# States of the sample tile read once and turned on TensorE; bf16 weights stored by SyncE; tokens loaded first

**Profiler page.** How to read it: one execution, slowest core, us unless ns; L and a number is a source line. 1 busy time by engine, 2 the same in 40 slices (tenths; PEclk the granted TensorE clock), 3 DMA queues, 4 the chain that set the end, 5 groups by cost and what they waited for, 6 DMA issues and landing times.

```text
span 2909.2 us, 63688 instructions; the slowest of 8 cores (2876.9 to 2909.2 us)
## 1 busy us (share of the span) xinstructions
PE 2341.0 (80%) x19460; PEld 1605.9 (55%) x19730; DVE 2078.8 (71%) x4601; ACT 1526.5 (52%) x3533; POOL 324.2 (11%) x587
## 2 busy tenths in 40 slices
PE   2457779898999898998999989999999899664334
PEld 1225556565666566666575656666666666432224
DVE  3337568888888888787887878888888878533435
ACT  2235446565656565655566656565666565431101
POOL 1001001010101010101010101010101010023220
PEclk9778899999999999999999999999999999785556
DMA  8767878567656665555666666665656555499886
GB/s 155 159 157 196 236 191 293 207 226 228 232 189 232 218 230 189 210 201 200 222 217 211 213 217 220 204 228 203 227 194 232 182 205 206 139 300 186 168 172 192
DMA packets 192159, 602.92 MB, mean 207 GB/s; under 512 B 36836, under 2 KB 113636, under 8 KB 131720
## 3 DMA queue, kind: packets, MB, share of 16 engines
q0 software_dynamic: 95840, 502.91, 55.5%
q1 hardware_dynamic: 95992, 95.94, 10.6%
HBM read 572.32 MB, written 70.39 MB: 221 GB/s over the span
## 4 chain that ended last, share of the span: by engine, by line
PE 38%; DMA 23%; DVE 23%; issue 10%; ACT 4%; DVEq 1%; SPq 1%; POOL 1%; ACTq 0%; another core or an unknown queue 0%; POOLq 0%
PE bank L601 16%; DMA wbf<-wbuf 10%; PE bank L693 6%; PE bank L666 3%; PE bank L684 3%; PE bank L855 3%; DMA sss<-hT 2%; DVE yt L1458 2%; DVE S L1475 2%; DVE Pt L1383 2%; DVE yt L1453 2%; DMA sss<-mT 2%; DMA sss<-xin 2%; DMA sss<-Sb 1%; DVE o L1395 1%
## 5 line engine op out<-in xcount | busy, mean ns | idle before, releaser
L601 PE MATMUL bank<-hT,wbuf 128*128 128x259 bf16 (+2 forms) x5504 | 720.1, 280 | 62.6 <-DVE k L1264 32.1
L1374 DVE SCALAR_TENSOR_TENSOR acc<-bank,prm_sb,acc 128x256 f32<-128x256 f32 x1152 | 539.0, 481 | 180.0 <-ACT acc L1038 96.3
L601 PEld LDWEIGHTS bank<-hT,wbuf 128*128 128x128 bf16 x5504 | 530.7, 101 | 192.0 <-issue 79.4
L1595 POOL DMA_DIRECT2D wbuf<-wbf x416 | 221.2, 532 | 2112.7 <-PE bank L601 987.8
L693 PE MATMUL bank<-wbuf,hT 128*128 128x512 bf16 x992 | 242.5, 383 | 30.0 <-DMA wbuf<-wall 20.1
L855 PE MATMUL bank<-ynT,wbuf 128*128 128x256 bf16 (+1 forms) x2176 | 253.3, 270 | 4.9 <-DMA wbuf<-wall 4.9
L1054 ACT ACTIVATE xbcT<-acc,prm_sb 128x256 bf16<-128x256 f32 (+1 forms) x408 | 203.3, 498 | 102.9 <-DVE acc L1374 100.4
L1038 ACT ACTIVATE acc<-bank,prm_sb 128x256 f32<-128x256 f32 x384 | 179.0, 470 | 116.8 <-PE bank L601 114.0
L855 PEld LDWEIGHTS bank<-ynT,wbuf 128*128 128x128 bf16 x2176 | 204.2, 98 | 46.0 <-issue 10.0
L1081 ACT ACTIVATE Pt<-bank 128x512 bf16<-128x512 f32 x248 | 134.6, 597 | 129.7 <-PE bank L722 129.6
L1117 ACT ACTIVATE Eb<-bank 128x512 bf16<-128x512 f32 x264 | 152.5, 604 | 60.9 <-PE bank L790 56.7
(11 more groups left out here) (235 smaller groups left out, 4347.5 us busy)
## 6 DMA issues: line engine op xcount, KB each, us to landing
wbuf<-wbf POOLq DMA_DIRECT2D x416, 1024.0 KB, 7.0
xin<-xp SPq DMA_DIRECT2D x64, 512.0 KB, 9.1
wbuf<-wall POOLq DMA_DIRECT2D x26, 1024.0 KB, 10.2
wbf<-wbuf POOLq DMA_DIRECT2D x26, 1024.0 KB, 11.7
yp<-sttr SPq DMA_DIRECT2D x64, 256.0 KB
Sb<-sssm SPq DMA_DIRECT2D x8, 512.0 KB, 7.1
hT<-sssm SPq DMA_DIRECT2D x8, 512.0 KB, 6.1
mT<-sssm SPq DMA_DIRECT2D x8, 512.0 KB, 5.2
```

The costliest lines, as they stand in the source:

```text
L601: i = T.matmul(bk[:, 0:n], lhsT=wbuf[ws][:, kc, cj * 128:(cj + 1) * 128], rhs=src[:, kc, 0:n], start=(kc == 0), stop=(kc == 7))
L1374: V.scalar_tensor_tensor(out=a, in0=src, scalar=w, in1=a, op0=ALU.mult, op1=ALU.add).then_inc(s_taps, 1)
L1595: G.dma_start(out=wbuf[w][:], in_=wbf[g] if t else wall[g]).then_inc(ld_w[w], 16)
```

**Old kernel.**

| | before |
|---|---|
| time, median of 3 (lowest to highest) | 2895.48 us (2894.33 to 2899.17) |
| the profiled execution's own time | 2911.33 us |
| its span, slowest core | 2909.2 us |
| TensorE matmul busy | 2341.0 us (80%) |
| VectorE busy | 2078.8 us (71%) |
| ScalarE busy | 1526.5 us (52%) |
| GpSimd busy | 324.2 us (11%) |
| read from and written to DRAM | 572.32 MB, 70.39 MB |

**Computes.**

```python
def step(h, inp):
    st, dec = inp
    return h * dec[..., None, None] + st, h          # new state; old one for y_off
...
y_off = jnp.einsum('bclgn,bcghpn,bclgh->bclghp', Cs, h_prev, jnp.exp(a_cs))
y = (y_diag + y_off).reshape(b, L, SSD_HEADS, SSD_HEAD_DIM)
```

**Modification.** There are three parts. (1) Samples: the transposed read of the states is gone. A unit is loaded and stored with four rows of the state beside each other in a partition, as pieces of 2 KB and not 512 B, in five buffers. GpSimd casts a unit to bf16 (`ut`), TensorE turns it in eight transposes, ScalarE copies it out of PSUM, TensorE multiplies it with C of that sample (`sy`), and the result is turned back in `y`. VectorE updates a unit with one pass (multiply and add) for each half. The output steps of the four groups of heads stand behind the last unit. (2) In tile 0, SyncE issues the stores of the weights. (3) At the start the tokens are loaded ahead of the rope tables and of `cf`, and the tables are prepared later.

```diff
-    for g in range(4):
-        sst = [[('sst', t, 4 * g + i)] for i in range(4)]
-        turns += [[('spre', t, g, 0)], sst[0], [('spre', t, g, 1)]]
-        for i in range(4):
-            turns += [attn[4 * g + i], gates[4 * g + i]] + (sst[i:i + 1] if i else [])
-        turns += ssd[9 + 5 * g:14 + 5 * g]
-    return turns + [[('gtanh', t, i)] for i in range(4)] + ssd[29:] + tail_turns(t)
+    for b in range(NB):
+        turns += [[('ut', t, 2 * b)], [('ut', t, 2 * b + 1)], [('sst', t, 2 * b)], attn[b], [('sst', t, 2 * b + 1)], gates[b], [('sy', t, b)]]
+    return turns + [[('gtanh', t, i)] for i in range(4)] + ssd[9:] + tail_turns(t)
...
+        yoT = S[:].rearrange("p (a l) -> p a l", a=16)
+        H8 = R[1][:, 0, :]
+        RM = R[1][:, 1, 0:64]
+        units = [zs[:, 1, :], Sb[:], hTw[1][:].rearrange("p a b -> p (a b)")[:, 0:2048], mT[:].rearrange("p a b -> p (a b)")]
         unit = [u.bitcast(F32).rearrange("p (c n) -> p c n", c=8) for u in units] + [xin[1][:].rearrange("p (c n) -> p c n", c=8)]
+        ub = [za[:, 1, :], qn[:].rearrange("p a b -> p (a b)")]
+        h0T = [xbcT[:, 8 * i:8 * i + 8, 128:256] for i in range(3)]
...
-                    if t != SMP:
+                    if t == SMP:
+                        bk, b, u = bank(s + ('o',))
+                        _, sb_, su_ = bank(('sy', t, NB - 1))
+                        pe.wait_ge(free[sb_], fcount[sb_, su_])
+                        open_bank(u, b)
+                        for c4 in range(4):
+                            i = T.transpose(bk[:, c4 * 128:(c4 + 1) * 128], yoT[:, g * 4 + c4, :], identf)
+                        i.then_inc(full[b], 1)
...
-                elif k == 'spre':
-                    _, _, g, part = s
-                    bk, b, u = bank(s[0:3])
-                    if part == 0:
-                        pe.wait_ge(s_cm, 2 * g + 3)
-                        open_bank(u, b)
-                    for bb in range(8 * part, 8 * part + 8):
-                        x = g * NB + bb
-                        pe.wait_ge(ld_h0[x % 8], 16 * (x // 8 + 1))
-                        i = T.matmul(bk[:, 0:512], lhsT=CM[:, bb, :], rhs=h0b[x % 8], start=(bb == 0), stop=(bb == NB - 1))
-                        i.then_inc(s_h0 if bb < NB - 1 else full[b], 1)
+                elif k == 'ut':
+                    x = s[2]
+                    bk, b, u = bank(s)
+                    pe.wait_ge(s_cast, x + 1)
+                    open_bank(u, b)
+                    bkb = bk[:].bitcast(BF16)
+                    for j in range(8):
+                        i = T.transpose(bkb[:, j * 128:(j + 1) * 128], ub[x % 2][:, j * 128:(j + 1) * 128], ident)
+                    i.then_inc(full[b], 1)
+                elif k == 'sy':
+                    bb = s[2]
+                    bk, b, u = bank(s)
+                    pe.wait_ge(s_silu, t * 24 + 8)
+                    open_bank(u, b)
+                    for x in (2 * bb, 2 * bb + 1):
+                        _, tb, tu = bank(('ut', t, x))
+                        pe.wait_ge(free[tb], fcount[tb, tu])
+                        for j in range(8):
+                            m = (x % 2 * 8 + j) * TS
+                            i = T.matmul(bk[:, m:m + TS], lhsT=h0T[x % 3][:, j, :], rhs=xbcT[:, 20 + x % 2 * 2 + j // 4, bb * TS:(bb + 1) * TS], start=True, stop=True)
...
+                elif k == 'ut':
+                    x = s[2]
+                    bk, b, u = bank(s)
+                    act.wait_ge(full[b], u)
+                    if x >= 3:
+                        _, sb_, su_ = bank(('sy', t, (x - 3) // 2))
+                    else:
+                        _, sb_, su_ = bank(('y', t - 1, 1, 3, 'd'))
+                    act.wait_ge(full[sb_], su_)
+                    A.activation(out=h0T[x % 3], in_=bk[:].bitcast(BF16).rearrange("p (a l) -> p a l", a=8), func=AF.Copy).then_inc(free[b], 1)
+                elif k == 'sy':
+                    bb = s[2]
+                    bk, b, u = bank(s)
                     act.wait_ge(full[b], u)
                     act.wait_ge(s_xraw, 48)
-                    A.activation(out=yoffs[:, g * 512:(g + 1) * 512], in_=bk[:, 0:512], func=AF.Copy).then_inc(free[b], 1)
+                    A.activation(out=yoT[:, :, bb * TS:(bb + 1) * TS], in_=bk[:, 0:128].rearrange("p (a l) -> p a l", a=16), func=AF.Copy).then_inc(free[b], 1)
...
-                        dve.wait_ge(ld_u[ui], 16 * uu)
-                        V.tensor_tensor(out=hv, in0=hv, in1=cdall[:, c0:c0 + 4, bb:bb + 1].to_broadcast([128, 4, 128]), op=ALU.mult).then_inc(s_h, 1)
+                    x = s[2]
+                    bb = x // 2
+                    if x % 2 == 0:
+                        _, cb_, cu = bank(('cdall', t, 0))
+                        dve.wait_ge(free[cb_], fcount[cb_, cu])
+                        _, tb, tu = bank(('btok', t, 0))
+                        dve.wait_ge(free[tb], fcount[tb, tu])
+                        if bb >= 2:
+                            _, pb, pu = bank(('sst', x - 3, 1))
+                            dve.wait_ge(full[pb], pu)
+                        V.tensor_scalar(out=Bm[bb % 2][:], in0=Btok[0][:], scalar1=cf[:, F_SEL + bb:F_SEL + bb + 1], scalar2=None, op0=ALU.mult).then_inc(s_bm, 1)
+                    dve.wait_ge(ld_u[x % NU], 16 * (x // NU + 1))
+                    dve.wait_ge(s_cast, x + 1)
+                    for gi in range(2):
+                        bk, b, u = bank(('sst', x, gi))
+                        hv = unit[x % NU][:, gi * 4:gi * 4 + 4, :]
+                        g = x % 2 * 2 + gi
                         dve.wait_ge(full[b], u)
-                        dve.wait_ge(s_h, x + 1)
-                        V.tensor_tensor(out=hv, in0=hv, in1=bk[:, 0:512].rearrange("p (c n) -> p c n", c=4), op=ALU.add).then_inc(s_h, 1)
+                        V.scalar_tensor_tensor(out=hv, in0=hv, scalar=cdall[:, g, bb:bb + 1], in1=bk[:, 0:512].rearrange("p (c n) -> p c n", c=4), op0=ALU.mult, op1=ALU.add).then_inc(s_h, 1)
...
-            def keep_weights(j):
-
-                t, g = wseq[j]
-                if t == 0:
-                    pool.wait_ge(ld_w[j % NW], 16 * (j // NW + 1))
-                    G.dma_start(out=wbf[g], in_=wbuf[j % NW][:]).then_inc(cvt[j % NW], 16)
-
-            for j in range(NW):
+            load_weights(0)
+            G.memset(Vt[:], 1.0).then_inc(s_init, 1)
+            for j in range(1, NW):
                 load_weights(j)
+            for t_ in (PA, PU, sinkrow, S, Sb):
+                G.memset(t_[:], 0.0).then_inc(s_init, 1)
...
-                    keep_weights(j)
...
-                        src = ssT_d[bb][:, g * 512:(g + 1) * 512].rearrange("n (c m) -> n c m", c=4)
-                        G.dma_start(out=h0b[x % 8], in_=src).then_inc(ld_h0[x % 8], 16)
+                elif k == 'ut':
+                    x = s[2]
+                    if x == 0:
+                        _, b, u = bank(('ogT', t - 1, 1, 1))
+                    elif x == 1:
+                        _, b, u = bank(('qT', t, 0))
+                    else:
+                        _, b, u = bank(('ut', t, x - 2))
+                    pool.wait_ge(full[b], u)
+                    pool.wait_ge(ld_u[x % NU], 16 * (x // NU + 1))
+                    G.tensor_copy(out=ub[x % 2], in_=unit[x % NU].rearrange("p c n -> p (c n)")).then_inc(s_cast, 1)
...
-            Y.dma_start(out=cf[:], in_=cf_d).then_inc(ld_cf, 16)
-            Y.dma_start(out=ropeq[:], in_=rope_d).then_inc(ld_rope, 16)
-            Y.dma_start(out=ropek[:], in_=rope_d).then_inc(ld_rope, 16)
...
+            def load_unit(x):
+                if x >= NU:
+                    sp.wait_ge(st_u[x % NU], 16 * (x // NU))
+                    sp.wait_ge(ld_u[x % NU], 16 * (x // NU))
+                Y.dma_start(out=unit[x % NU].rearrange("p (g c) n -> p g c n", g=2), in_=ss_d[x // 2, x % 2 * 1024:(x % 2 + 1) * 1024, :].rearrange("(g p c) n -> p g c n", g=2, c=4)).then_inc(ld_u[x % NU], 16)
+
             for s in steps:
                 k, t = s[0], s[1]
                 n, nch = ntok(t)
+                if s in wfirst and t == 0:
+                    j = wfirst[s]
+                    sp.wait_ge(ld_w[j % NW], 16 * (j // NW + 1))
+                    Y.dma_start(out=wbf[wseq[j][1]], in_=wbuf[j % NW][:]).then_inc(cvt[j % NW], 16)
...
+                    if (t, c) == (0, 1):
+                        Y.dma_start(out=ropeq[:], in_=rope_d).then_inc(ld_rope, 16)
+                        Y.dma_start(out=ropek[:], in_=rope_d).then_inc(ld_rope, 16)
+                        Y.dma_start(out=cf[:], in_=cf_d).then_inc(ld_cf, 16)
...
+                    for x in range(3):
+                        load_unit(x)
...
-                elif k in ('cdall', 'sst'):
-
-                    def load_unit(x):
-                        ui, uu = x % 4, x // 4
-                        if uu:
-                            sp.wait_ge(st_u[ui], 16 * uu)
-                            sp.wait_ge(ld_u[ui], 16 * uu)
```

(112 more changed lines are left out.)

82 lines of the change are left out of this document (16 added, 66 removed).

**Outcome.** The edit saved 2.9% of the run time.

| | before | after |
|---|---|---|
| time, median of 3 | 2895.48 us | 2814.57 us |
| lowest to highest | 2894.33 to 2899.17 us | 2808.89 to 2912.77 us |
| span of the profiled execution | 2909.2 us | 2807.9 us |

The ratio of after to before is 0.9705, 95% interval 0.9683 to 0.9727: 85 us less (2895.48 x 0.0295). The run of 2912.77 us had one die at a lower clock than the other; the ratio leaves it out, and 0.9705 x 2895.48 = 2810 us is what the experiments are compared with.

The account below looks back on a forecast made before the run. The prediction took waits for weight stores to bound the start, until TensorE takes over, and store latency to bound the samples. Its sum was 2895 - 70 - 65 = 2760 us, range 2700 to 2815 us.

Parts of the forecast that it names:

- Start: Start of the run: weight groups at the DMA's own pace and tokens loaded earlier, minus 70 us in all.
- The stores: Tile 0: weight stores issued as groups land, a group every 9.3 us instead of 13.1 us, counted as 55 us saved.
- The earlier tokens: Start of the run: tokens no longer wait for the rope tables (21.64 us), counted as 15 us saved.
- Sample tile: Samples at the end of the run: one read of the states and rows of 2 KB, minus 65 us in all.
- The stage: The 32 state units: 6.2 us each instead of 7.9 us, store latency still setting the period, 198 us, minus 55.
- The wait ahead of the stage: Before the first state store: the 22.68 us wait for transposed state goes, about minus 25 us with its issues.
- The tail: End of the run: output of all four groups comes behind the last unit, plus 15 us.
- The strongest way to slower: Samples: in-order engines lock step, 28 us a sample and not 15.8, ending at 3010 us; slower had chance 0.03.

**Why the prediction was right in the main and off in its terms.**

The main cause of the outcome is twofold. In the sample tile, states are no longer read twice: with most of the second read taken out of the kernel before and no compute changed, it took 0.985 of its time, 43 us less, about what the whole of the sample part gave (41 us when it was made alone). In tile 0 the loads of the weights no longer wait for a store that is issued only when the store before it has landed: with only the stores put back on GpSimd's queue, after loses 30 of its 85 us. Added one by one, the parts go 2895 us, 2855 with the samples' part alone, 2840 with the earlier tokens too, 2810 with the stores on SyncE as well.

**Direction and mechanism.** The forecast was 2760 us in a range of 2700 to 2815; the time was 2810 us by the ratio, 2814.57 us by the median, so just inside the slow end of the range. Faster was right, and so were the two places and their mechanisms, but of 135 us forecast 85 came, and both sums were too large.

**Start: 70 us forecast, about 40 to 45 measured.** This is the step that missed most for its size: the count of weight groups that bind the path, and the sum of two savings ahead of one landing. It had two terms.

- The stores, 55 us: measured 30 us beside early tokens, and about 38 us beside late ones (a kernel with the sample part alone took 0.9859 of before, and 0.9727 with the stores on SyncE as well; the two ratios come from different chips). The pace was forecast well: 9.3 us a group from the old 13.1 us, measured 9.8 us, at a DMA share of 1.01. The count was wrong. I took the groups that bind the path to be most of the 21 that are loaded after the first five. The chain of after leaves the weights at 151 us, with the queries' matmuls, the 14th group in order. The load of that group is issued 44 us earlier than before (127.2 against 171.6 us), and as a load takes 24 us and not 10 us to land, some 30 us of that are left: just what the tokens of tile 1 gain (29.9 us). By the 18th group the store starts 79 us earlier (192.8 against 271.8 us), which the tokens don't show: the chain of after holds no wait for weights between 151 and 258 us. The last groups of tile 0 are on it again, and in their time the gain grows to 37.4 us at the tokens of tile 3; no run tells what each of them adds.
- The earlier tokens, 15 us: measured 15 us with the old stores, but 0 to 6 us with the new ones. With the rope tables and `cf` in front again, after took 2816 us and not 2810, and the matmuls on the queries' last group began at 153 and not 151 us. I added the two as if they were independent, though both shorten the way to the same moment, the landing of the 14th group, and with the DMA engines full from the start an earlier TensorE only waits longer.

**Sample tile: 65 us forecast, 41 to 44.5 measured.** Its parts:

- The stage, 55 us forecast, 39.5 measured. That the store's latency would go on setting the period was right: SyncE spends 137.7 of 170 us in waits for stores, and with each load issued one unit later the kernel took 2758 us, 52 us less. The new period was mis-sized a little, 6.46 us and not 6.2, so the stage takes 200 us and not 198. Most of the miss is in the old one: the forecast took 253 us from the slowest core, where the median core has 239.8 us (7.74 us a unit). The rows of 2 KB, which the forecast counted beside the second read, gave 8 to 9 us when they alone were undone. The stage's 239.8 us went to 195.6 with most of the second read left out of before, to 209.3 with one read, rows of 512 B and the new casts, turns and order, and to 200.3 with rows of 2 KB: the new work on the other engines, which the forecast put at nothing, took back some 14 us.
- The wait ahead of the stage, 25 us forecast, 19.7 measured. The wait of 22.68 us for transposed states is gone, but others took a part of its place; no run tells what each of them costs. In the trace of after, the new order of `dxe` costs VectorE 9.25 us where two plain passes took 2 x 1.22 us before, and the first cache of keys lands late:

```profile
2533.65 9.25 DVE L1455 TENSOR_TENSOR dxe<-xtok,dte 128x512 bf16<-128x512 bf16 x4
```

```profile
2557.64 14.35 DMA xn<-ckT
```

  (The first line is from the timeline of VectorE: start, length, engine, line, operation, tiles, count. The second is from the chain of waits, where the four `dxe` passes stand too.)
- The tail, 15 us more forecast, 14.8 measured.

**The strongest way to slower**, five engines in lock step, did not come about. Its 28 us a sample were worked out from no row. A sample takes 12.9 us (2 x 6.46), set by SyncE, and with the loads one unit later the same casts, turns and updates fit in 9.6 us.

**What to carry to other kernels.**

When a stream gets faster, count how many of its pieces the path really waits for, until another engine takes over; the pieces behind that point only make slack. Two savings ahead of the same landing do not add. Where a chain is made of DMA and the DMA engines are a third idle, look for the queue that waits for what it has just issued: letting it wait one step later gave 52 us here, more than leaving out the second read of the states (43 us).

**What the runs showed of the hardware.**

- A strided order is dear on VectorE: `dxe` as 512 bf16 in an (8, 16, 4) order took 2.43 to 2.66 us, while 1024 bf16 in plain order took 1.22 us, about four times as much for an element. No run changed the order alone.
- Fuller DMA engines make each transfer slow and the stream fast. A weight group landed in 24.7 us (median) in after and in 10.2 us before, at 9.8 and 13.1 us a group. The Trainium skill, page "DMA: Bandwidth & Descriptors", section "Issuing engines are not separate DMA queues", says that issuing from several engines saves only the sequencer's time, since all share the same 16 DMA engines. The trace agrees that the 16 engines are shared, with a share of 1.01 at most. But in this case the second issuing engine gave more than the sequencer's time: it raised the share from 0.70 to 1.01 and gave 30 us, as it changed the order of the waits.
- Rows of 512 B cost queue q1 3.58 us of the 16 engines for a MB (52.8% of 160 us for 23.61 MB, after with rows of 512 B), rows of 2 KB 3.20 us (49.8% of 160 us for 24.87 MB, after). In the kernel before, with the second read beside it, it was 3.77 us (44.7% of 250 us for 29.66 MB), so not all of that is the rows'.
- The second read made some stores slow, not all: 41 of 256 took over 11 us with it and none without most of it, while the median only went from 6.6 to 5.8 us.
- Two kernels whose start is the same as that of before reached the sample tokens 4.6 us later and 9.6 us earlier than before in the traces, so a difference of under 10 us between two traces at that point proves nothing; the 15 us of the earlier tokens rest on the timed rounds of one chip.
